# Value rows stored panel by panel, and work moved across three stage boundaries of a two-layer decoder step

## The chip, the cores and the metric

The kernel runs on one core of a Trainium2 chip. The metric is the device time of one launch in microseconds. Before the change three runs took 2804.16, 2799.79 and 2799.94 us (median 2799.94). One further execution was taken by the hardware profiler; all rows below are from it. Engines are named as in the profile: PE is TensorE's matmul, PEld its weight load, DVE is VectorE, ACT is ScalarE, POOL is GpSimd, SP is SyncE, which issues nearly all DMAs.

## The reference, cut to what matters

```python
def trunk_layer(l, x, c, samp, W):
    mod = silu(c) @ w_ada[l] + b_ada[l]
    sh1, sc1, g1, sh2, sc2, g2 = split(mod, 6)
    h = rmsnorm(x, g_norm1[l]) * (1 + sc1) + sh1
    p = h @ w_in[l] + b_in[l]
    qa, ka, va, ia, fa, oa, u, qc, kc, vc, fc = split_cols(p)
    ha = sigmoid(oa) * head_norm(mlstm(qa, ka, va, ia, fa, state))   # matrix memory, 384 wide
    hb = pool_mix(u, hist)                                           # causal averages, 256 wide
    hc = fox(qc, kc, vc, log_sigmoid(fc), paged cache)               # forgetting attention, 384 wide
    x = x + g1 * (concat(ha, hb, hc) @ w_out[l])
    h2 = rmsnorm(x, g_norm2[l]) * (1 + sc2) + sh2
    return x + g2 * (square(relu(h2 @ w_up[l])) @ w_down[l])
```

There are two layers, 1024 prompt tokens and 8 samples of 4 tokens with 2048 cached tokens each in pages of 128. Everything is float32. The keys, values and states of the new tokens are outputs too.

## The kernel before

**Tiling.** The 1056 tokens lie along the free dimension in three parts of 352 (`NCH`, `CW`); a model dimension of 1024 is eight tiles of 128 partitions (`KT`). Each float32 number is split into a high and a low float32r number, and a product of a weight tile and an activation tile is three matmuls of 128x128 by 128x352: high by high, high by low, low by high. So one part of one panel (128 output columns) is 24 matmuls. The high half of a weight panel is a cast on POOL or ACT (`split_high`, L295), the low half a subtraction on DVE (`split_low`, L300), from a raw panel that SP loads (L289).

**Stages.** A layer is three blocks, and every engine meets the others at the end of each block: the projection (21 panels in `ORDER`, with the matrix memory's units between them), the attention, and the output projection with the MLP. Each engine runs its own list of instructions in the order in which it is written; semaphores order them against each other.

**End of the projection.** SP loads page numbers of the cache, issues pages (`page_in`, L1499), waits until every product is done, issues page 5, waits until all panels are out of PSUM, and stores the values of the new tokens, three panels in one transfer (`o_v`, L783). PE does the last panels part by part (`third`, L853); `turn_heads(CH)` (L960) transposes the samples' mixture of the matrix memory between them, once DVE has normalized it. `turn_values` (L972) transposes the values for the attention, and ACT (L1169) and DVE (L1441) copy them out.

**Attention.** Units i = 0 to 23 are a pair of heads by a chunk of 128 queries; beside unit i goes a part of sample i//3, whose keys and values come from a ring of 24 pages that SP fills as pages come free. `Fb`, a broadcast of the forget sums, is written by DVE (L1831) and ACT (L1965) over the first two value panels of `F`, so the first write waits for the store `o_v`. `PT` pieces 4 and 5 lie over panels 1 and 2. PE's `new()` (L1696) needs `Fb`'s copies and the queries `Qb` that POOL lays out (L1610). ACT's first exponential (L1980) loads its function table.

**Output projection and MLP.** The mixture, eight tiles of 128x1056 in `F` (`MIX`), is split like the rest: for part 0 ACT casts the high halves into `hH` (L2257) and DVE subtracts the low halves into `hL` (`mix_low`, L2300); for parts 1 and 2 POOL casts (L2100). DVE also splits output panel 1 after the fourth subtraction. `hH` lies over the key and value panels of `F`, `hL` over the mixture itself. The matmuls of all these products stand at L307 (`part_product`).

**Across the layers.** At the end of layer 0's MLP the next layer's first norm has begun: DVE makes the low halves `aL` (L633) of parts 0 and 1. The next projection (`begun`) starts with PE's sums of squares for part 2 (L593), then panels 0 and 1 part by part, with the spread of the norm (L604) at the sixth tile.

Of the kernel before, what the change touches and what calls it, by code (L numbers as in the profile page):

```python
# [24 lines left out]
KT = DM // P  # L25
# [34 lines left out]
def trunk(nc, xT, cT, consts, suffix, params, g_final, w_first, first_params, w_ada, next_params, w_in, w_out, w_ff, state, hist, kv, lfT, pages,  # L60
# [639 lines left out]
    def projection(l):  # L700
# [12 lines left out]
        S = {n: sem(f"unit_{n}") for n in names}  # L713
        chain = sem("in_chain")
        cached, cacheable = sem("in_values_moved"), sem("in_values_turned")
        sam = lambda t, r=HA: t[0:r, SEQ:TOK].rearrange("p (b t) -> p b t", b=NB)
        pro = lambda t, r=HA: t[0:r, 0:SEQ].rearrange("p (b t) -> p b t", b=CH)
        hp = lambda h: slice(64 * (h % 2), 64 * (h % 2) + 64)
# [17 lines left out]
        with nc.Block() as block:  # L736
            @block.sync
            def _(sp):
# [38 lines left out]
                for n, page in enumerate([page_number(sp, n) for n in range(len(early))]):  # L777
                    page_in(sp, l, n, page)
                first_numbers.update({n: page_number(sp, n) for n in range(len(early), PAGES)})
                sp.wait_ge(s["done"], NCH * NPAN)  # L780
                page_in(sp, l, len(early), first_numbers[len(early)])
                sp.wait_ge(s["room"], NCH * NPAN)
                sp.dma_start(o_v[bass.ds(l, 1)].rearrange("a p b n -> (a p) b n"), F[:, VC:VC + 3, :]).then_inc(row_store, 16)  # L783
                for n in range(len(early) + 1, 2 * GP + 1):
                    page_in(sp, l, n, first_numbers[n])
                sp.wait_ge(late_store, 64)
# [59 lines left out]
            def _(pe):  # L846
# [151 lines left out]
                if begun:  # L998
                    pe.wait_ge(s["split"], 2)
                    sums(pe, 1)  # L1000
                    for part in range(NCH):
                        if part == NCH - 1:
                            pe.wait_ge(N["few"], 1)
                        for n in range(2):
                            for k in range(KT):
                                if part == NCH - 1 and n == 0:
                                    pe.wait_ge(N["low"], k + 1)
                                last = part_product(n, part, k, aH, aL)
                                if part == 0 and n == 0 and k == 5:
                                    spread(pe, 1)  # L1010
                            last.then_inc(s["done"], 1)
                else:
                    panel_pair(pe, s, N, aH, aL)
                nc.tensor.matmul(PS[:, 6, 0:3 * P], ident, con[:, CONST["head"]][:, 0:3 * P], start=True, stop=True).then_inc(ada_clean, 1)
                pe.wait_ge(ada_clean, 1)
                for n in range(2, NPAN):
                    u = n - START
                    third(n, 0)
                    conditions(3 * (n - 2))
                    if n == 6:  # L1020
                        turn_rows()
                    if 0 <= u <= CH:
                        begin(u)
                    if u == CH + 3:
                        turn_heads(CH)
                    third(n, 1)
                    conditions(3 * (n - 2) + 1)
                    if 1 <= u <= CH:
                        turn_heads(u - 1)
                    if u == CH + 2:  # L1030
                        finish(CH)
                    third(n, 2)
                    conditions(3 * (n - 2) + 2)
                    if n == 6 or n == 7:
                        pool_product(n - 6)
                    if 0 <= u < CH:
                        finish(u)
# [403 lines left out]
                    nc.vector.tensor_copy(vC[0:m, t, :], PS[0:m, (3 + t) % 8, 0:384])  # L1441

    MIX = (OA, OA + 1, OA + 2, U, U + 1, QC, QC + 1, QC + 2)
    PAIRS, QW = HC // 2, PAST // 4 + NT
    GP = 4
    STEPS = PAGES // GP
# [93 lines left out]
    def attention(l):  # L1540
# [1 line left out]
        names = ("filled", "act", "dve", "qk", "low", "exp", "inverted", "new_out", "chain", "zero", "query", "cumulated", "fill", "min", "past_exp", "pad",  # L1542
                 "past_mixed", "gap", "share", "weights", "selected", "masks", "rows")
        S = {n: sem(f"fox_{n}") for n in names}
        values_out = sem("in_rows_out")
        out_loaded, out_high, out_split = [sem(f"ff_loaded{n}") for n in range(2)], sem("ff_high"), sem("ff_split")
        lfl = [sem(f"fox_sums{i}") for i in range(3)]
        kvl = [sem(f"fox_kv{i}") for i in range(RING)]
        hp = lambda e: slice(64 * e, 64 * e + 64)
# [12 lines left out]
        with nc.Block() as block:  # L1562
# [28 lines left out]
            def _(pool):  # L1591
# [29 lines left out]
                for i in range(NU):  # L1621
                    b, part = divmod(i, 3)
                    if i == 0:
                        is_empty(pool, ("new",))
                        fill(0)
                    if part == 0:
                        pool.wait_ge(S["past_exp"], b + 1)
                        nc.gpsimd.tensor_copy(PN[:, b, NT * b:NT * b + NT], LFb[b % 3][:, QW - NT:QW]).then_inc(S["pad"], 1)
                    if part == 1 and b + 1 < NB:
                        fill(b + 1)  # L1630
                    if i in (2, CH + 2):
                        spread_rows(i // CH + 1)
                for n in range(2):
                    pool.wait_ge(out_loaded[n], 16)
                    is_full(pool, ("turned", NU - 1, n, chunks(NU - 1) - 1))
                    nc.gpsimd.tensor_copy(whi[n][:], raw[n][:]).then_inc(out_high, 1)
# [170 lines left out]
            def turned_copy(eng, copy, name, u):  # L1807
                for e in range(2):
                    for a in range(chunks(u)):
                        key = ("turned", u, e, a)  # L1810
                        if slots[index[key]][1] == name:
                            is_full(eng, key)
                            at_ = piece[u, e, a]
                            if at_ >= 6:
                                is_full(eng, ("mixed", piece_user[at_ - 6]))
                            m = min(4, units[u][1] + 1 - 4 * a)
                            copy(PT[at_ % 6][:, 0:m, :], PS[:, bank[key], 0:m * P].rearrange("p (k n) -> p k n", k=m)).then_inc(S[name], 1)

            @block.vector
            def _(dve):  # L1820
                link = chain_on(dve, S["chain"])

                def forget(j):
                    for half in range(2):
                        key = ("forget", j, 0, half)
                        is_full(dve, key)
                        if j == 0 and half == 0:
                            dve.wait_ge(values_out, 64)
                        if j and half == 0:
                            dve.wait_ge(S["low"], 2 * CH * j)  # L1830
                        nc.vector.tensor_copy(Fb[:, 0, half * 512:(half + 1) * 512], PS[:, bank[key], :]).then_inc(S["dve"], 1)  # L1831
# [98 lines left out]
                for i in range(NU + 2):  # L1930
# [17 lines left out]
                    if i < NU:  # L1948
                        dve.wait_ge(S["exp"], 2 * i + 2)
                        invert(i)  # L1950
                    if i == 0:
                        new()
                    if i == LAST:
# [10 lines left out]
            def _(act):  # L1964
                copy = lambda out, in_: nc.scalar.activation(out, in_, ACT.Copy)  # L1965

                def forget(j):
                    for half in range(2):
                        key = ("forget", j, 1, half)
                        is_full(act, key)  # L1970
                        if j == 0 and half == 0:
                            act.wait_ge(values_out, 64)
                        if j and half == 0:
                            act.wait_ge(S["low"], 2 * CH * j)
                        copy(Fb[:, 1, half * 512:(half + 1) * 512], PS[:, bank[key], :]).then_inc(S["act"], 1)
# [13 lines left out]
                def past_turned(b):  # L1989
# [3 lines left out]
                        is_full(act, ("past mixed", b - 2))  # L1993
                    copy(PTs[b % 2][:], PS[:, bank[key], :].rearrange("p (k n) -> p k n", k=GP)).then_inc(S["act"], 1)

                for i in range(NU + 2):
                    if i < NU:
                        if i % CH == 0:
# [17 lines left out]
    def out_and_mlp(l):  # L2016
# [52 lines left out]
        with nc.Block() as block:  # L2069
# [42 lines left out]
            def _(pe):  # L2112
# [80 lines left out]
                for g in range(FF_GROUPS):  # L2193
                    for j in range(0 if g else 2, KT):
                        panel(pe, s, up(g, j), hH, hL, condition_rows, fold_rows)
                    if g == last_group:
                        by_phases(1, (aH, aL), lambda part, k: pe.wait_ge(s["used"], up(g, k) + 1))
                        if last_layer:
                            late_sums(1)
                            end[1](pe, 1)  # L2200
                        continue
                    for j in range(KT):
                        if j == 0:
# [5 lines left out]
            def _(act):  # L2209
# [43 lines left out]
                                    tile_high(act, 0, k)  # L2253
                        square_part(run, ph, KT - 1)

                for k in range(KT):
                    nc.scalar.activation(hH[:, k, cut(0)], F[:, MIX[k], cut(0)], ACT.Copy).then_inc(high, 1)  # L2257
                nc.scalar.activation(SA["spare"][:], c("eps"), ACT.Sqrt)
                by_phases(0)
# [19 lines left out]
            def _(dve):  # L2279
# [83 lines left out]
                    if not final:  # L2363
                        low(dve, 0, KT - 1)

                for k in range(KT):
                    mix_low(0, k)
                    if k == 3:
                        split_low(dve, 1)
                for k in range(KT):  # L2370
                    mix_low(1, k)
                by_phases(0)
# [199 lines left out]
```

## Time and profile before

| what | value |
| --- | --- |
| median of three runs | 2799.94 us |
| profiled execution, span | 2801.3 us |
| PE busy | 2711.2 us (97%) |
| DVE, ACT, POOL busy | 1234.9, 644.0, 263.6 us |
| PE waited for the first weights, L474 | 22.7 us in 4 waits |
| PE waited for pages, L1712 | 9.1 us in 4 waits |
| PE waited for `hL`, L307 | 6.6 us in 4 waits |

The profile gives no time of the profiled execution besides its span. PE is the engine to watch: a wait on another engine counts only where PE waits behind it. TensorE's clock is granted at one of two levels, which the table of windows shows as a share of full speed: 1.00 is 2.4 GHz, 0.50 is 1.2 GHz.

### The profile page before, as it was taken

To read this page: it belongs to the slowest core of one execution; us is meant where nothing else is said; L and a number is where in the kernel's file an instruction comes from. 1 tells how busy PE (TensorE), PEld (TensorE's weight loads), DVE (VectorE), ACT (ScalarE), POOL (GpSimd) and SP (SyncE) were. 2 spreads that over 40 slices of the span, in tenths; PEclk is the share of its full clock that TensorE was granted. 3 is DMA by queue.
4 is the path that set the end of the run, shared out by engine and by line. 5 is a ranking of instruction groups with operands and counts; after the bars stand their busy time and mean duration, and the time that the engine had idled before them with its cause. 6 is when DMAs were issued, how large, how long until landed. Compare 5 with 4: busy or idle time off the path is not lost. (4 is left out here: it accounts for less than half of the span.)

```text
span 2801.3 us, 48407 instructions
## 1 busy us (share of the span) xinstructions
PE 2711.2 (97%) x20524; PEld 2531.6 (90%) x20524; DVE 1234.9 (44%) x2205; ACT 644.0 (23%) x1058; POOL 263.6 (9%) x344
## 2 busy tenths in 40 slices
PE   5999989999999999999999999899999999999998
PEld 4999976699999999999989999666999999999998
DVE  5625535557423423324457354456563243242344
ACT  4334324423101101001132442343221000000012
POOL 1101100020000000001111110001100000000010
PEclk9999999999999999999999999899999999999999
DMA  8440159731222221111134101895212111111111
GB/s 310 151 108 31 67 211 328 265 115 40 82 91 85 82 91 58 56 46 46 61 112 118 51 31 62 296 347 214 75 49 79 46 46 50 42 59 46 46 55 69
DMA packets 106873, 295.37 MB, mean 105 GB/s; under 512 B 19605, under 2 KB 32790, under 8 KB 104610
## 3 DMA queue, kind: packets, MB, share of 16 engines
q1 hardware_dynamic: 106498, 291.49, 30.6%
q8 instruction: 163, 2.67, 0.4%
q0 software_dynamic: 160, 0.79, 0.1%
q14 instruction: 52, 0.43, 0.0%
HBM read 269.61 MB, written 22.63 MB: 104 GB/s over the span
## 5 line engine op out<-in xcount | busy, mean ns | idle before, releaser
L307 PE MATMUL PS<-hH,whi 128*128 128x352 f32 x1632 | 533.9, 327 | 8.2 <-DVE hL L2300 6.6
L307 PE MATMUL PS<-hL,whi 128*128 128x352 f32 x1632 | 524.9, 322 | 0.0
L307 PE MATMUL PS<-hH,wlo 128*128 128x352 f32 x1632 | 524.5, 321 | 0.0
L307 PE MATMUL PS<-aH,whi 128*128 128x352 f32 x1344 | 439.9, 327 | 4.0 <-PEq L384 3.5
L307 PE MATMUL PS<-aL,whi 128*128 128x352 f32 x1344 | 432.8, 322 | 0.0
L307 PE MATMUL PS<-aH,wlo 128*128 128x352 f32 x1344 | 432.3, 322 | 0.0
L295 POOL CAST whi<-raw 128x1024 fp32r<-128x1024 f32 x158 | 167.1, 1058 | 1660.1 <-PE PS L307 1332.7
L307 PEld LDWEIGHTS PS<-hH,whi 128*128 128x128 f32 x1632 | 307.4, 188 | 16.9 <-issue 12.7
L307 PEld LDWEIGHTS PS<-hL,whi 128*128 128x128 f32 x1632 | 308.0, 189 | 0.0
L307 PEld LDWEIGHTS PS<-hH,wlo 128*128 128x128 f32 x1632 | 307.3, 188 | 0.0
L853 PE MATMUL PS<-aH,whi 128*128 128x352 f32 x912 | 304.6, 334 | 1.9 <-ACT F L1053 1.9
L853 PE MATMUL PS<-aH,wlo 128*128 128x352 f32 x912 | 294.9, 323 | 0.0
L853 PE MATMUL PS<-aL,whi 128*128 128x352 f32 x912 | 294.6, 323 | 0.0
L307 PEld LDWEIGHTS PS<-aH,whi 128*128 128x128 f32 x1344 | 253.8, 189 | 9.4 <-issue 4.7
L307 PEld LDWEIGHTS PS<-aL,whi 128*128 128x128 f32 x1344 | 254.3, 189 | 0.0
L307 PEld LDWEIGHTS PS<-aH,wlo 128*128 128x128 f32 x1344 | 253.6, 189 | 0.0
L300 DVE TENSOR_TENSOR wlo<-raw,whi 128x1024 fp32r<-128x1024 f32 x160 | 195.6, 1223 | 130.5 <-POOL whi L295 129.0
L2384 DVE TENSOR_TENSOR aH<-ev 128x1056 fp32r<-128x1056 f32 x64 | 84.2, 1315 | 272.1 <-ACT ev L2269 272.1
L2269 ACT ACTIVATE ev<-PS 128x1056 f32<-128x1056 f32 x64 | 67.5, 1055 | 573.0 <-PE PS L307 573.0
L853 PEld LDWEIGHTS PS<-aH,whi 128*128 128x128 f32 x912 | 172.9, 190 | 8.5 <-issue 4.2
L853 PEld LDWEIGHTS PS<-aL,whi 128*128 128x128 f32 x912 | 173.3, 190 | 0.4
L853 PEld LDWEIGHTS PS<-aH,wlo 128*128 128x128 f32 x912 | 173.0, 190 | 0.0
(369 smaller groups left out, 3633.7 us busy)
## 6 DMA issues: line engine op xcount, KB each, us to landing
KVp<-kv SPq DMA_DIRECT2D x256, 384.0 KB, 7.2
raw<-w_ff SPq DMA_DIRECT2D x128, 512.0 KB, 3.6
raw<-w_in SPq DMA_DIRECT2D x42, 512.0 KB, 3.6
wad_single<-w_ada SPq DMA_DIRECT2D x40, 512.0 KB, 3.6
wad<-w_ada SPq DMA_DIRECT2D x32, 512.0 KB, 5.6
x_spill<-x SPq DMA_DIRECT2D x2, 4224.0 KB, 14.0
wada<-w_first SPq DMA_DIRECT2D x8, 1024.0 KB, 6.8
raw<-w_out SPq DMA_DIRECT2D x16, 512.0 KB, 4.4
```

The source lines that it names most:

```text
L295: nc.gpsimd.tensor_copy(home(n)[0][:], raw[spot(n)][:]).then_inc(s["high"], 1)
L300: nc.vector.tensor_tensor(wl[:], raw[spot(n)][:], wh[:].bitcast(F32), ALU.subtract).then_inc(s["split"], 1)
L307: last = nc.tensor.matmul(PS[:, 3 * p + part, 0:CW], w[:, k, :], a[:, k, part * CW:(part + 1) * CW], start=k == 0 and w is wh and a is hig ...
L853: last = nc.tensor.matmul(PS[:, part, 0:CW], w[:, k, :], a[:, k, part * CW:(part + 1) * CW], start=k == 0 and w is whi[n % 2] and a is aH, ...
L2269: nc.scalar.activation(three(ev[n % 2][:]), banks(n % 2), ACT.Relu).then_inc(s["room"], NCH)
L2384: link(nc.vector.tensor_tensor(aH[:, j, :], t, t, ALU.mult))
```

## The change

There are five edits. The store of the values becomes three stores of one panel: two stand behind the page numbers, ahead of the wait for the last product, and the third where the single one stood; the attention's `Fb` waits for the first two only, and `PT` 4 and 5 for all three. `turn_heads(CH)` moves behind the part of the panel that it stood ahead of. Tiles 0 and 1 of the mixture, part 0, are split inside the attention, by POOL at units 18 and 20 and DVE at 20 and 22, and the split of output panel 1 moves behind the last of part 0's subtractions. ACT begins the attention with an exponential of one number. At the end of layer 0's MLP, PE does the 24 products of the next layer's panel 0, part 0, and the next projection leaves them out.

```diff
@@ projection, SP
+                def values_rows(j):
+                    sp.wait_ge(s["room"], NCH * (NPAN - 2 + j))
+                    sp.dma_start(o_v[bass.ds(l, 1), :, j].rearrange("a p n -> (a p) n"), F[:, VC + j, :]).then_inc(value_rows[j], 16)
+                values_rows(0)
+                values_rows(1)
                 sp.wait_ge(s["done"], NCH * NPAN)
                 page_in(sp, l, len(early), first_numbers[len(early)])
-                sp.wait_ge(s["room"], NCH * NPAN)
-                sp.dma_start(o_v[bass.ds(l, 1)].rearrange("a p b n -> (a p) b n"), F[:, VC:VC + 3, :]).then_inc(row_store, 16)
+                values_rows(2)
@@ projection, PE
                     sums(pe, 1)
+                    pe.sem_inc(s["done"], 1)
...
-                        for n in range(2):
+                        for n in range(0 if part else 1, 2):
...
-                                if part == 0 and n == 0 and k == 5:
+                                if part == 0 and k == 5:
                                     spread(pe, 1)
...
+                    third(n, 1)
                     if u == CH + 3:
                         turn_heads(CH)
-                    third(n, 1)
@@ attention, POOL
+                    if i in (2 * CH + 2, 2 * CH + 4):
+                        pool.wait_ge(S["low"], 4 * CH)
+                        k = (i - 2 * CH) // 2 - 1
+                        nc.gpsimd.tensor_copy(mix_tile(hH, k), mix_tile(F, MIX[k])).then_inc(mix_high, 1)
@@ attention, DVE
                         if j == 0 and half == 0:
-                            dve.wait_ge(values_out, 64)
+                            dve.wait_ge(values_out, 80)
...
                         invert(i)
+                    if i in (2 * CH + 4, 2 * CH + 6):
+                        k = (i - 2 * CH) // 2 - 2
+                        dve.wait_ge(mix_high, k + 1)
+                        nc.vector.tensor_tensor(mix_tile(hL, k), mix_tile(F, MIX[k]), mix_tile(hH, k).bitcast(F32), ALU.subtract).then_inc(mix_low, 1)
@@ attention, ACT
+                nc.scalar.activation(share[0:1, 0:1], c("eps", 1), ACT.Exp)
@@ MLP, PE, end of layer 0
+                        else:
+                            pe.wait_ge(s["split"], NP + 1)
+                            for k in range(KT):
+                                pe.wait_ge(N["low"], 2 * KT + k + 1)
+                                part_product(0, 0, k, aH, aL)
@@ output projection, ACT and DVE
-                for k in range(KT):
+                for k in range(MIXED_EARLY, KT):
                     nc.scalar.activation(hH[:, k, cut(0)], F[:, MIX[k], cut(0)], ACT.Copy).then_inc(high, 1)
...
-                for k in range(KT):
+                for k in range(MIXED_EARLY, KT):
                     mix_low(0, k)
-                    if k == 3:
-                        split_low(dve, 1)
+                split_low(dve, 1)
```

On PE, at the end of layer 0, the two branches end the block and L593 begins the next projection; `whi_65` is panel 0's high half and `dlo_92` the last down-projection panel's low half. Before:

```order
L307 MATMUL PS<-aH,dlo_92 128x352
L2069 UNCONDITIONAL_BRANCH
L845 UNCONDITIONAL_BRANCH
L593 MATMUL PS<-end_sums_491,con 32x88 x4
L593 MATMUL PS<-end_square_493,con 32x88 x4
L307 MATMUL PS<-aH,whi_65 128x352
L307 MATMUL PS<-aL,whi_65 128x352
L307 MATMUL PS<-aH,wlo_67 128x352
```

On PE at the same place, now (the three rows ahead of the branch are the last of 24 that stand behind the `dlo_92` row):

```order
L307 MATMUL PS<-aH,whi_65 128x352
L307 MATMUL PS<-aL,whi_65 128x352
L307 MATMUL PS<-aH,wlo_67 128x352
L2090 UNCONDITIONAL_BRANCH
L850 UNCONDITIONAL_BRANCH
L593 MATMUL PS<-end_sums_491,con 32x88 x4
L593 MATMUL PS<-end_square_493,con 32x88 x4
L307 MATMUL PS<-aH,whi_66 128x352
```

Panel 0's part 0 has moved ahead of the block's end, and panel 1 (`whi_66`) is the first product behind the sums.

On DVE, at the end of the attention and the start of the output projection; `wlo_67` and `wlo_68` are the low halves of output panels 0 and 1. Before:

```order
L1960 TENSOR_TENSOR wlo_67<-raw_63,whi_65 128x1024
L1925 COPY F<-PS 128x3x32
L1562 UNCONDITIONAL_BRANCH
L2278 UNCONDITIONAL_BRANCH
L2300 TENSOR_TENSOR hL<-F,hH 128x352 x4
L300 TENSOR_TENSOR wlo_68<-raw_64,whi_66 128x1024
L2300 TENSOR_TENSOR hL<-F,hH 128x352 x12
```

On DVE at the same place, now:

```order
L1980 TENSOR_TENSOR wlo_67<-raw_63,whi_65 128x1024
L1941 COPY F<-PS 128x3x32
L1571 UNCONDITIONAL_BRANCH
L2304 UNCONDITIONAL_BRANCH
L2326 TENSOR_TENSOR hL<-F,hH 128x352 x6
L300 TENSOR_TENSOR wlo_68<-raw_64,whi_66 128x1024
L2326 TENSOR_TENSOR hL<-F,hH 128x352 x8
```

Two subtractions have gone from the block's start into the attention, and the split of panel 1 stands behind six of them instead of behind four.

On SP, at the end of the projection, where the page numbers have been loaded; `KVp_570` is page 5. Before:

```order
L1492 ISA x2
L1499 ISA
L1499 DMA KVp_570<-kv 128x768
L783 DMA o_v<-F 128x3168
L1499 ISA
L1499 DMA KVp_571<-kv 128x768
```

On SP at the same place, now:

```order
L1499 ISA x2
L783 DMA o_v<-F 128x1056 x2
L1506 ISA
L1506 DMA KVp_570<-kv 128x768
L783 DMA o_v<-F 128x1056
L1506 ISA
L1506 DMA KVp_571<-kv 128x768
```

Two thirds of the store stand ahead of page 5, and SP issues two DMAs more than before.

## Rows read from the trace of the kernel before

**Rows 1.** The page's first lines: span, then busy time of each engine.

```profile
span 2801.3 us, 48407 instructions
...
PE 2711.2 (97%) x20524; PEld 2531.6 (90%) x20524; DVE 1234.9 (44%) x2205; ACT 644.0 (23%) x1058; POOL 263.6 (9%) x344
```

**Rows 2.** Waits of PE: line, releaser; us in total, times, longest.

```profile
PE PS L1712 <- DMA KVp<-kv: 9.1, 4, 4.3
...
PE PS L307 <- DVE hL L2300: 6.6, 4, 2.7
...
PE PS L1696 <- DVE Fb L1831: 2.0, 1, 2.0
...
PE PS L960 <- DVE headss L1367: 1.3, 2, 0.7
PE PS L1696 <- POOL Qb L1610: 1.3, 1, 1.3
```

**Rows 3.** Timeline at the layer boundary: start, us, instruction [idle before <-releaser].

```profile
1437.04 0.94 DVE L633 SCALAR_TENSOR_TENSOR aL<-end_wide,mod,aH 128x704 fp32r<-128x704 f32 x1
1438.89 0.52 PE L593 MATMUL PS<-end_sums,con 128*32 128x88 f32 x8 [3.91 <-DVEq L1379]
...
1449.06 4.04 SPq L289 DMA_DIRECT2D raw<-w_in  x1
...
1462.69 1.04 POOL L295 CAST whi<-raw 128x1024 fp32r<-128x1024 f32 x1 [7.24 <-PE PS L307]
```

**Rows 4.** Windows: us, busy of PE, PEld, DVE, ACT, POOL (instructions), clock, DMA, GB/s.

```profile
1439.00:1445.00 6.00, 6.00 (x34) 5.54 (x34) 0.70 (x1) 0.33 (x1) 0.85 (x1) 0.53 0.97 382
567.50:574.30 6.80, 6.08 (x21) 5.48 (x20) 6.80 (x12) 2.32 (x5) 3.51 (x4) 0.50 1.03 404
574.40:582.00 7.60, 7.60 (x49) 7.60 (x48) 1.34 (x4) 0.00 (x0) 5.25 (x10) 1.00 0.35 137
558.00:561.00 3.00, 1.37 (x21) 1.07 (x20) 2.52 (x7) 0.94 (x3) 2.07 (x2) 1.00 0.26 107
```

**Rows 5.** DMA issues from 1438 to 1460: KB each, us to landing.

```profile
raw<-w_in SPq DMA_DIRECT2D x2, 512.0 KB, 7.0
```

**Rows 6.** Timeline from attention to output projection, layer 0.

```profile
565.66 2.89 DVE L2300 TENSOR_TENSOR hL<-F,hH 128x352 fp32r<-128x352 f32 x4 [1.04 <-ACT hH L2257]
568.47 1.49 DVE L300 TENSOR_TENSOR wlo<-raw,whi 128x1024 fp32r<-128x1024 f32 x1
...
566.54 0.40 PE L307 MATMUL PS<-hH,whi 128*128 128x352 f32 x1 [2.68 <-DVE hL L2300]
...
574.37 0.32 PE L307 MATMUL PS<-hH,whi 128*128 128x352 f32 x1
```

**Rows 7.** The same in layer 1.

```profile
1944.93 2.89 DVE L2300 TENSOR_TENSOR hL<-F,hH 128x352 fp32r<-128x352 f32 x4 [1.04 <-ACT hH L2257]
...
1952.26 0.32 PE L307 MATMUL PS<-hH,whi 128*128 128x352 f32 x1
```

**Rows 8.** Timeline of DVE and POOL late in layer 0's attention.

```profile
538.49 1.09 DVE L1842 CUSTOM_DVE_ANT_0 Trow<-Fb,PS 128x896 f32<-128x896 f32 x1 [1.17 <-PE PS L1662]
...
546.62 0.19 POOL L1628 COPY PN<-LFb 128x4 f32<-128x4 f32 x1 [18.24 <-ACT LFb L1986]
```

**Rows 9.** Timeline from projection to attention, both layers: the store, `Qb`, `Fb`, the table, page waits.

```profile
385.15 0.35 SPq L783 DMA_DIRECT2D o_v<-F  x1
...
392.64 0.47 POOL L1610 COPY Qb<-F 64x32 f32<-64x32 f32 x2
...
392.66 1.29 DVE L1831 COPY Fb<-PS 128x512 f32<-128x512 f32 x2 [4.05 <-DMA o_v<-F]
...
393.75 1.28 ACT L1980 ACT_TABLE_LOAD   x1
...
424.75 0.87 PE L1712 MATMUL PS<-KVp,Qb 128*32 128x128 f32 x12 [3.31 <-DMA KVp<-kv]
...
1804.27 1.08 PE L1712 MATMUL PS<-KVp,Qb 128*32 128x128 f32 x16 [4.34 <-DMA KVp<-kv]
```

More of the change, by code:

```diff
@@ L715, in projection @@
         cached, cacheable = sem("in_values_moved"), sem("in_values_turned")
+        value_rows = (row_store, row_store, pool_store)
         sam = lambda t, r=HA: t[0:r, SEQ:TOK].rearrange("p (b t) -> p b t", b=NB)
@@ L1443, in trunk @@
     MIX = (OA, OA + 1, OA + 2, U, U + 1, QC, QC + 1, QC + 2)
+    MIXED_EARLY = 2
     PAIRS, QW = HC // 2, PAST // 4 + NT
@@ L1544, in attention @@
         S = {n: sem(f"fox_{n}") for n in names}
-        values_out = sem("in_rows_out")
+        values_out, last_values_out = sem("in_rows_out"), sem("in_pool_out")
         out_loaded, out_high, out_split = [sem(f"ff_loaded{n}") for n in range(2)], sem("ff_high"), sem("ff_split")
+        mix_high, mix_low = sem("out_mix_high"), sem("out_mix_split")
+        mix_tile = lambda t, k: t[:, k, 0:CW]
         lfl = [sem(f"fox_sums{i}") for i in range(3)]
@@ L1813, in turned_copy @@
                             at_ = piece[u, e, a]
+                            if at_ in (4, 5):
+                                eng.wait_ge(values_out, 80)
+                                eng.wait_ge(last_values_out, 64)
                             if at_ >= 6:
@@ L1971, in forget @@
                         if j == 0 and half == 0:
-                            act.wait_ge(values_out, 64)
+                            act.wait_ge(values_out, 80)
                         if j and half == 0:
```

## The prediction, made before the changed kernel was run

> **What bounds the kernel now.** I read the page first, then PE's waits, then the timeline around each wait that the change touches, and last the windows for TensorE's clock. PE is busy for 97% of the span [rows 1], so an edit pays only where it fills or shortens one of PE's idle stretches, or where it keeps the clock at full level in a stretch behind one. The waits that the five edits aim at are few: PE waited for `hL` for 6.6 us in four waits, for `Fb` 2.0, for the samples' normalized heads 1.3 in two, and for pages 9.1 [rows 2]. The longest single one is at the layer boundary: 3.91 us ahead of the sums [rows 3].
>
> The clock adds to these. After the idle at the layer boundary the window 1439 to 1445 has a granted clock of 0.53, and after the idle at the output projection 567.5 to 574.3 has 0.50 [rows 4], the level of 1.2 GHz; 574.4 to 582 has 1.00, that of 2.4 GHz. The same 128x352 matmul costs 6.08/21 = 0.29 us in the one and 7.60/49 = 0.155 us in the other (0.159 between neighbours in a dense run). So each of them done at half clock costs 0.13 us more.
>
> **The change part by part.** The layer boundary (one place). Before, PE's last old product ends at 1438.89 - 3.91 = 1434.98 and PE idles until the sums. DVE's last low half, that of tile 7, ends at 1437.04 + 0.94 = 1437.98, and the sums come 0.91 later, which I take as the price of the meeting of the engines and of the clearing between two blocks [rows 3]. Now 24 products stand in that idle stretch: 24 x 0.159 = 3.82 us, from 1434.98 to 1438.80. Only tile 7 could wait: its three products come due at 1434.98 + 21 x 0.159 = 1438.3, after 1437.98. PE is then the last at the meeting, by 0.82, and the sums begin at about 1439.7. The new idle is about 0.9 us. Two things are won behind it: the 24 products are gone from the projection, 3.82 us at full clock, and the 18 products between sums and spread, which ran at half clock before, run at full clock: 18 x (0.293 - 0.159) = 2.4. Less the 0.82, that is 3.82 + 2.41 - 0.82 = 5.4 us. If the clock halves all the same, 3.0.
>
> What is late next there: SP starts its list 0.82 later, and the load of panel 2, issued at 1449.06 [rows 3] and some 7.0 us on its way [rows 5], lands at about 1456.9 instead of 1456.1. POOL's cast of it waited for PE until 1462.69 [rows 3], and would now be due 5.4 us earlier, at 1457.3. Transfer and demand nearly meet; I cost it at 0, and at 1 us at most.
>
> Attention to output projection (two places). Before, PE waits 2.68 us for the first `hL` in layer 0 (as long in layer 1) and then runs at the pace of DVE, 2.89/4 = 0.72 us a tile, and of the half clock; the second panel starts at 574.37 in layer 0 [rows 6] and at 1952.26 in layer 1 [rows 7]. Now tiles 0 and 1 are ready, PE starts right behind the meeting of the engines, and DVE's six remaining subtractions run from the same start: 565.66 + 6 x 0.72 = 570.0. The split of panel 1, moved behind them, takes 1.49 [rows 6] and ends at 571.5; it is now the last thing that panel 1 waits for. 574.37 - 571.5 = 2.9 us are won. In layer 1: 1944.93 + 4.34 + 1.49 = 1950.8, so 1952.26 - 1950.8 = 1.5. Both together 4.4. This supposes full clock: PE would be busy two thirds of the time (three matmuls, 0.48, in each 0.72). The row 558 to 561, where PE was busy 1.37 of 3.00 us and the clock stayed at 1.00 [rows 4], is the nearest one, and I go by it. At half clock a tile costs 0.88 and panel 1 also runs partly at that level; I bound the two places from below by 2.4.
>
> What this adds in the attention hides: each subtraction (0.5 to 0.72 us) stands ahead of a reduction for which DVE waits, 1.17 us at the first of the two places, and POOL's two casts stand in an idle of 18.24 us that ends at 546.62 [rows 8]. If the cover were gone, each would cost its 0.72: four of them, 2.9 us.
>
> Projection to attention (two places). The move of `turn_heads` removes a wait of 0.68 and one of 0.66 [rows 2]. In layer 0 PE and, behind its transposes, ACT's copies are last at the end of the block, so the block ends 0.7 earlier. In layer 1 SP is the last, held by the transfers that it issues; I give it 0.1. The earlier store frees `Fb`, for which DVE waited 4.05 us [rows 9] and PE 2.0. PE's `new()` needs POOL's `Qb` too, which in layer 1 is what it waited for, 1.3 [rows 2]; in layer 0 the last two copies of `Qb` begin at 392.64, 0.47 for the pair, and those of `Fb` at 392.66 [rows 9], so that only some 0.3 goes. The table, 1.28 us of ACT [rows 9], comes off ACT's chain. But at step 3 of the pages PE waits 3.31 in layer 0 and 4.34 in layer 1, for transfers that SP issues in its own time from the start of the block [rows 9]: what PE gains ahead of them it waits there. I take 0.7 + 0.3 + 0.1 = 1.1 for all of it. From below: two more issues in each layer ahead of page 5, at 0.35 each [rows 9], would push both pages and SP's end by 0.7 a layer: 1.1 becomes -1.4. From above: if the pages came early enough, 2.0 of `Fb`, 1.28 of the table, and both heads' waits would be won, 4.6.
>
> Here a rule of the Trainium skill speaks against the change. Its page "DMA: Bandwidth & Descriptors", section "Anatomy of one DMA — SWDGE (gpsimd) path", gives each DMA about 2.0 us that don't shrink with its size, so that three stores cost 4.0 us more than one. The trace has only the one store: issued at 385.15, `Fb` follows at 392.66 [rows 9]. With 4.0 us on the queue in each layer the sum would be 10.9 - 1.1 - 8.0 = 1.8 us; I don't take it: SP was free again 0.35 us after the issue [rows 9], and the transfers behind the store ran beside it.
>
> The sum: 5.4 + 4.4 + 1.1 = 10.9 us. The span is 2801.3, and the profile shows nothing of what lies around it; the median of the runs is 1.4 below the span, so I take the sum off the median: 2799.94 - 10.9 = 2789.0.
>
> **The rivals.**
> 1. The clock falls all the same, at the boundary after an idle of 0.9 us and at the output projection after 1.3 us. For it: the stretches behind the long idles ran at 0.53 and 0.50 [rows 4]. Against it: the idles there were 3.91 and 2.68, and the sparse stretch 558 to 561 stayed at 1.00. Sum 3.0 + 2.4 + 1.1 = 6.5, time 2793.4. The Trainium skill, "TensorE: Matmul & The Clock Gate", Part 1, says that the clock follows how busy PE has been lately; by that rule both outcomes are open at PE's two thirds.
> 2. The value stores hold SP up: both pages and the meeting come later by two issues of 0.35 a layer, and nothing is won there. For it: pages are what PE waits for most. Sum 5.4 + 4.4 - 1.4 = 8.4, time 2791.5.
> 3. The early tiles are hidden anyway: panel 2 of the output projection is loaded and split in time of its own, and PE waits there for what it gained. Sum 5.4 + 1.1 = 6.5, time 2793.4. Against it: PE's rows show no wait behind the four [rows 2].
> 4. Slower: DVE stops at its new wait for POOL's cast. If the cast for unit 20 came only behind POOL's copy at 546.62 [rows 8], DVE would stand ahead of the reduction that began at 538.49, PE behind it, for 8.1 us and the copy, cast and subtraction behind it (0.2 and twice about 0.7), 9.7 in each layer: 19.4 - 10.9 = 8.5 us slower, 2808.4. It decides whether the cast runs before or after 546.62; in the order of POOL's instructions it stands before that copy, which speaks against it.
> 5. More than forecast: the earlier transfers shorten the page waits too, up to the upper bound of that part, 3.5 more: 2785.5.
>
> **How the numbers follow.** Forecast 0.42, rival 1 0.22, rival 2 0.11, rival 3 0.07, rival 4 0.03, rival 5 0.15. A measurement of this kernel can tell about 0.2%, 5.6 us, from no change: below 2794.3 is faster. The forecast and rivals 2 and 5 lie there by more than 2 us (0.68); rivals 1 and 3 lie 0.9 under it, so I give half of their 0.29 to faster and half to no change: 0.82 with rounding, 0.15 and 0.03. The range runs from 2784.5, a little beyond rival 5, to 2796.5, the worse side of rivals 1 and 3 with a lost cover of 2.9; it leaves out rival 4 and tails.
>
> **What would show it.** In the profile after: the idle ahead of the sums at the boundary falls from 3.91 to about 0.9, and the window behind them has a clock of 1.00 (0.5 means rival 1). PE's wait for `hL` falls from 6.6 to under 2, and the second output panel begins about 6.4 us after the meeting of the engines in both layers. The wait for the heads is gone, that for `Fb` too. The page waits of step 3 stay at 3 to 4.5 us; if they shrink, rival 5; if they grow by 0.7, rival 2. No wait of DVE on POOL's `hH` in the attention; one of several us is rival 4. The prediction is wrong if PE waits for panel 2 at the layer boundary, or if the page waits move by more than 1 us.

## The result, and the profile after

The changed kernel takes 2796.52 us (median of 20 runs, 2792.22 to 2801.15) against 2801.94 us before (20 runs, 2797.24 to 2806.86): a ratio of 0.9984, 95% interval 0.9977 to 0.999, or 4.5 us faster (2.8 to 6.4); the two medians by themselves differ by 5.4. The forecast was 10.9 us, so that less than half of it came. The time lies 0.02 us above the range's end of 2796.5, and that range was counted from 2799.94, the median of three runs, 2.0 below that of the 20.

The profiled execution after has a span of 2799.3 us, and it is the slowest of its 20, so the two spans differ by 2.0 us only. Single executions of one kernel differ by more than the whole gain. The main stages are therefore compared below over the profiles of several kernels.

PE's waits in the kernel after (line, releaser; us in total, times, longest), which answer to [rows 2]:

```profile
PE PS L1725 <- DMA KVp<-kv: 12.9, 7, 4.2
...
PE PS L1659 <- POOL row_spread L1605: 5.8, 2, 4.1
...
PE PS L307 <- DVE olo L300: 2.6, 2, 1.3
...
PE PS L1709 <- POOL Qb L1619: 2.5, 2, 1.8
PE PS L307 <- PEq L1571: 2.4, 2, 1.4
...
PE PS L593 <- DVEq L1385: 0.9, 1, 0.9
...
PE PS L307 <- DVE wlo L300: 0.7, 1, 0.7
```

The waits for `hL` (6.6; the meeting of the engines, 2.4 in two waits for PEq L1571, is left of them), for `Fb` (2.0) and for the samples' normalized heads (1.3) are gone, and the 3.91 at the layer boundary is 0.9. But there are others in their place. `row_spread` is the first thing of POOL in the attention's block, so a wait for it tells of the meeting of the engines at the end of the projection, and a long one of a late meeting. Before it was:

```profile
PE PS L1646 <- POOL row_spread L1596: 3.1, 2, 1.7
```

The waits for pages were 9.1. The wait for `olo`, the low half of output panel 2, is new, and where PE waited for `Fb` it now waits for POOL's `Qb`, 2.5 us in the two layers together.

The layer boundary after, in the timeline (start, us, instruction, idle before) and in windows (us, busy of PE, PEld, DVE, ACT, POOL, clock, DMA, GB/s), which answer to [rows 3, 4]:

```profile
1439.98 0.36 PE L593 MATMUL PS<-end_sums,con 128*32 128x88 f32 x8 [0.88 <-DVEq L1385]
```

```profile
1434.00:1440.00 6.00, 5.12 (x36) 4.80 (x35) 4.25 (x9) 2.32 (x5) 0.04 (x1) 1.00 0.00 0
1440.00:1445.00 5.00, 4.86 (x45) 4.20 (x46) 1.19 (x2) 0.34 (x1) 0.94 (x1) 1.00 0.91 356
```

The idle is 0.88 us and the clock behind it 1.00, as the prediction had worked out for this step.

The start of the output projection in layer 0, on PE, DVE and POOL, which answers to [rows 6]:

```profile
567.22 0.40 PE L307 MATMUL PS<-hH,whi 128*128 128x352 f32 x1 [1.44 <-PEq L1571]
573.36 0.43 PE L307 MATMUL PS<-hH,whi 128*128 128x352 f32 x1 [0.67 <-DVE wlo L300]
586.49 0.43 PE L307 MATMUL PS<-hH,ohi 128*128 128x352 f32 x1 [1.34 <-DVE olo L300]
...
583.23 2.07 DVE L2326 TENSOR_TENSOR hL<-F,hH 128x352 fp32r<-128x352 f32 x2
585.22 1.21 DVE L300 TENSOR_TENSOR olo<-raw,ohi 128x1024 fp32r<-128x1024 f32 x1
...
578.58 1.04 POOL L295 CAST ohi<-raw 128x1024 fp32r<-128x1024 f32 x1 [6.35 <-DMA raw<-w_out]
579.56 4.08 POOL L2121 CAST hH<-F 128x352 fp32r<-128x352 f32 x8
583.59 1.33 POOL L295 CAST ohi<-raw 128x1024 fp32r<-128x1024 f32 x1
```

PE starts 1.44 us behind its last work instead of 2.68, and panel 1 begins 6.1 us behind that start, as forecast. Then comes what the forecast left to rival 3: PE is at panel 2 by 585.15 and waits 1.34 us for its low half. DVE makes it behind two subtractions that took 2.07 us together, and beside them POOL was casting. In the kernel before POOL had ended by then, the pair took 0.95, and the split of panel 2 (`olo`) came behind it:

```profile
577.74 3.41 POOL L2100 CAST hH<-F 128x352 fp32r<-128x352 f32 x8
581.09 1.04 POOL L295 CAST ohi<-raw 128x1024 fp32r<-128x1024 f32 x1
...
584.01 0.95 DVE L2300 TENSOR_TENSOR hL<-F,hH 128x352 fp32r<-128x352 f32 x2
584.88 1.22 DVE L300 TENSOR_TENSOR olo<-raw,ohi 128x1024 fp32r<-128x1024 f32 x1
```

That split ended at 586.10, and PE began panel 2 at 586.15 (in layer 1 at 1963.95 and 1964.01). So there was no wait before, and no slack either: whatever lengthens DVE's chain there is a wait of PE.

POOL's list there hangs on the transfer of panel 2 (the 6.35 us that it waits), which SP issues behind the first part of x at the block's start and which doesn't move with PE.

The end of the projection in layer 1 after, on SP, ACT and PE:

```profile
1757.82 0.83 SPq L783 DMA_DIRECT2D o_v<-F  x2
1758.85 0.63 SPq L1506 DMA_DIRECT2D KVp<-kv  x1
1759.52 1.20 SPq L783 DMA_DIRECT2D o_v<-F  x1
1760.91 3.98 SPq L1506 DMA_DIRECT2D KVp<-kv  x5
...
1760.29 0.48 ACT L1175 ACTIVATE vC<-PS 32x384 f32<-32x384 f32 x1 [0.16 <-PE PS L977]
1763.90 1.28 ACT L2016 ACT_TABLE_LOAD   x1 [3.13 <-PEq L737]
...
1764.36 1.64 PE L1659 MATMUL PS<-forget_parts,row_spread 38*128 38x512 f32 x3 [4.10 <-POOL row_spread L1605]
```

ACT has copied the last values at 1760.77 and then idles 3.13 us for the meeting. SP is still issuing: two stores, page 5, the third store, which took 1.20 us to issue, and three pages. PE waits 4.10 us; it had 1.74 in this place before, where SP's rows were:

```profile
1762.97 0.34 SPq L1499 DMA_DIRECT2D KVp<-kv  x1
1763.36 0.43 SPq L783 DMA_DIRECT2D o_v<-F  x1
1763.98 4.37 SPq L1499 DMA_DIRECT2D KVp<-kv  x4
```

Slow issues stand there too: pages 7 and 8 took 1.42 and 1.08 us. From the issue of page 5 to the end of that of page 8 SP needed 4.22 us before and 4.57 now, so the third store and what is slow behind it add 0.35. The larger addition is the 1.03 us from the first of the two early stores to page 5, on an SP that is already behind PE.

### The profile page after: what moved, and what is told of

It is laid out like the page before. It is cut to its first block and busy times, and to the rows that moved or that the text cites. A ratio compares the mean times of both kernels' runs of the same rounds, so it can differ in the third digit from the quotient of the medians.

```text
span 2799.3 us, 48419 instructions
## 1 busy us (share of the span) xinstructions
PE 2708.5 (97%) x20524; PEld 2528.5 (90%) x20524; DVE 1240.5 (44%) x2205; ACT 643.1 (23%) x1056; POOL 265.3 (9%) x348
## 5 line engine op out<-in xcount | busy, mean ns | idle before, releaser
L858 PEld LDWEIGHTS PS<-aL,whi 128*128 128x128 f32 x912 | 173.3, 190 | 0.4
```

The source lines that it names most:

```text
L858: last = nc.tensor.matmul(PS[:, part, 0:CW], w[:, k, :], a[:, k, part * CW:(part + 1) * CW], start=k == 0 and w is whi[n % 2] and a is aH, ...
```

## The experiments

Each kernel ran on the chip beside the kernel before; a ratio is to that one, with its 95% interval. 1 us is 0.036%.

**The parts alone.** The first kernel has only the 24 products at the end of layer 0's MLP.

```diff
+                            pe.wait_ge(s["split"], NP + 1)
+                            for k in range(KT):
+                                pe.wait_ge(N["low"], 2 * KT + k + 1)
+                                part_product(0, 0, k, aH, aL)
```

> The kernel before with one edit of the change, the 24 products of the next layer's panel 0, part 0, ahead of the block's end. The forecast: 5.4 us faster (about 0.19%). The rival, by which SP's list of pages paces layer 1's attention, so that time won ahead of it is partly waited off at the pages: the boundary gains 5.4 to 5.7 us in the trace up to the end of layer 1's projection, and 1.5 to 3 us of it are gone by the end of that attention, so 2.5 to 4 us faster in all.

Measured: 0.9984 (0.9976 to 0.9993), 4.5 us faster. From panel 2 of layer 0's output projection to the transposes of the values in layer 1, its profile has 1171.3 us against 1177.1 before, 5.8 less. Over all profiles of this study that stretch is 1171.1 us with the edit (eight, 1169.1 to 1172.2) and 1176.3 without (six, 1173.7 to 1177.1). The next attention (here and below from the first product with `row_spread` to the last one ahead of the output projection) took 173.3 us against 175.0 before and 173.0 and 173.1 in two other kernels without the edit, so the profile shows nothing waited off there. By the stage the forecast stands for this part and the rival falls; the time alone, with its interval of 2.0 to 6.7 us, allows both.

The second has only the two tiles in the attention, with the later split of panel 1.

> The kernel before with one edit of the change, two mixture tiles split in the attention and panel 1's split moved behind the six others. The forecast: 4.4 us faster. The rival, by which panel 2 of the output projection now is what PE waits for: each layer wins 2.9 or 1.5 us at panel 1 and gives 1.3 back at panel 2, where PE waits for DVE's low half; 1.8 us faster in all, with a new wait of PE for olo of 1.2 to 1.4 in each layer.

Measured: 0.9998 (0.9989 to 1.0006), no difference that can be told; the 4.4 lie outside the interval, the rival's 1.8 inside. Its waits on PE:

```profile
PE PS L307 <- DVE olo L300: 2.5, 2, 1.3
...
PE PS L307 <- DVE wlo L300: 1.1, 2, 0.5
```

The wait for `hL` is gone and 2.5 us for `olo` are there, as the rival said.

The third has only the three edits at the projection's end: the stores, the heads, the exponential.

> The kernel before with three edits of the change: value rows stored in three, the heads turned a part later, the exponential ahead of the attention. The forecast: 1.1 us faster. The rival, by which SP's two more issues and its stalls behind the third store make it the last at the end of the projection: the wait for row_spread grows by about 0.3 us in layer 0 and by 2 us in layer 1, and the whole is 0 to 2 us slower.

Measured: 1.0011 (1.0003 to 1.002), 3.1 us slower. Its waits:

```profile
PE PS L1717 <- DMA KVp<-kv: 10.9, 6, 3.5
PE PS L1651 <- POOL row_spread L1601: 7.7, 2, 4.5
```

Here the forecast had the wrong sign, and the loss is above the rival's upper end of 2 us, though its interval (0.8 to 5.6) holds that too. The late meeting alone is 4.6 us more than before in this execution, of which the moved heads win back 1.3.

These were then taken apart. The fourth has only the three stores, the fifth only the heads and the exponential.

> The kernel before with one edit of the change, the values stored in three transfers. If the stores cost the time that the three edits at the attention's start cost together (3 us slower), this one is 2 to 4 us slower, with PE's waits for row_spread at 4.5 to 7.7 us instead of 3.1. If the moved heads or the exponential cost it, this one is within 1 us of before.

Measured: 1.0006 (0.9996 to 1.0015), 1.7 us slower, but the interval holds no change; `row_spread` 5.5 us, pages 11.1.

> The kernel before with two edits of the change, the heads turned a part later and the exponential ahead of the attention. If the stores cost the time, this one is 0 to 1.3 us faster than before and the waits for row_spread stay near 3 us. If the earlier start of PE at the end of the projection only lengthens the waits, it is the same as before.

Measured: 1.0001 (0.9991 to 1.001); `row_spread` 3.4 us, pages 8.7. The traces put the late meeting with the stores, and the heads' 1.3 us don't show in the time, whose interval could hide them. By time alone the two can't be told apart.

**Panel 2 of the output projection.** The changed kernel, with SP's load of panel 2 ahead of x:

```diff
-                load_x(0)
                 for n in range(2, AHEAD):
...
                     load(sp, n)
+                    if n == 2:
+                        load_x(0)
```

> The changed kernel with one more edit: SP loads panel 2 of the output projection's weights ahead of the first half of x instead of behind it. If that panel's landing (11 us behind the block's start) is what puts POOL's casts beside DVE's last two subtractions ahead of panel 2, POOL is done before them, the pair takes 0.95 us instead of 2.07, PE's two waits for olo of 1.3 us go, and the kernel is 2.6 us faster than the changed one. If DVE is bound by the residual ahead of it, nothing changes.

Measured: 0.9975 (0.9965 to 0.9985), 7.0 us faster than before, 2.5 more than the change itself, as expected, though the two intervals overlap. No wait for `olo` is left, and on POOL and DVE it looks like this:

```profile
573.35 2.03 POOL L295 CAST ohi<-raw 128x1024 fp32r<-128x1024 f32 x1
575.33 5.78 POOL L2122 CAST hH<-F 128x352 fp32r<-128x352 f32 x8
582.26 1.04 POOL L295 CAST ohi<-raw 128x1024 fp32r<-128x1024 f32 x1 [1.16 <-DMA raw<-w_out]
...
584.20 0.95 DVE L2327 TENSOR_TENSOR hL<-F,hH 128x352 fp32r<-128x352 f32 x2
```

POOL no longer waits for panel 2, it is done with the mixture at 581.1, and DVE's pair is back at 0.95. The stretch from the attention's end to panel 2, over all profiles of this study (a place is one layer of one profile):

| kernels | places | mean us | from, to |
| --- | --- | --- | --- |
| without the two early tiles | 12 | 21.31 | 20.88, 22.35 |
| with them | 6 | 20.67 | 20.21, 21.09 |
| with them, panel 2 ahead of x | 10 | 19.33 | 18.94, 19.47 |

So the edit was worth 0.64 us a layer, and 1.98 where the transfer is out of its way; the forecast had 2.2. Up to panel 1 the early tiles win 2.0 us a layer as well (9.51 us without them, 7.51 with them), so what went missing went at panel 2.

**The stores and SP's list.** With panel 2 ahead of x, first the single store again, then the three stores with pages 6 to 8 issued in the attention's block:

> The changed kernel with panel 2 of the output projection loaded ahead of x, and the values stored in one transfer again, where the single store stood. If the two additional stores are what makes SP the last at the projection's end, PE's waits for row_spread fall from 3.7 us in the kernel with panel 2 ahead of x to about 3, the wait for the store at Fb comes back (2 us in layer 0), and the kernel is 1 to 3 us faster than that one, 8 to 10 faster than before. If the stores are innocent (the moved heads or the exponential cost the time), it stays at 7.

Measured: 0.9964 (0.9951 to 0.9977), 10.1 us faster than before, against 7.0 with three stores; the intervals overlap. The expected sign did not come: PE's waits for `row_spread` rose from 3.7 to 4.8 us instead of falling to 3, with one store only. So the stores aren't all that makes SP late.

> The changed kernel with panel 2 ahead of x, and pages 6 to 8 issued by SP behind the end of the projection's block instead of ahead of it. If SP's stalls on those pages hold the meeting of the engines, the waits for row_spread fall below 3 us in sum (from 3.7 to 5.8) and the attention of layer 1 starts 1 to 2.5 us earlier behind the projection; whether that lasts depends on the pages: if SP's list paces the attention, the page waits grow by as much and the time stays within 1 us.

Measured: 0.9979 (0.997 to 0.9989). `row_spread` fell to 2.6 us, so what SP still had to issue was what made the meeting late. But the time is 5.9 us below before and not better than the 7.0 with those pages ahead. Its two attentions took 176.3 and 176.2 us, the longest pair but one: what PE won at the start was lost inside. The page waits didn't grow, as the expectation would have had it where SP's list paces the attention; they were 8.9 us against 12.0. TensorE's clock stood at 0.50 for 37.5 us of the two attentions, against 30.7.

How late SP already is decides what the additional stores cost. SP issues its first early page 8.6 to 11.1 us ahead of PE's first transpose of the values, and this differs from place to place in kernels with one and the same list. The time from that transpose to the first `row_spread` product, in us, one number a place, for places with like starts:

| SP's first early page ahead of the first transpose | one store | three stores |
| --- | --- | --- |
| 9.4 us, heads as before | 4.58, 4.91 | 5.71, 6.16 |
| 8.6 to 8.7 us, heads moved | 5.05, 5.10, 6.06 | 6.40, 6.41, 7.27, 7.62 |
| 10.2 to 10.3 us, heads moved | 4.60, 4.62, 4.62 | 4.79, 4.82, 4.83, 5.05, 5.29, 5.32 |

Where SP starts late, the two additional stores cost 1.2 to 1.5 us a layer at the meeting; where it starts early, 0.4. The moved heads bring PE 0.7 earlier to an SP that comes no earlier, so that their gain turns into waiting there (4.58 and 4.91 without them, 5.05 to 6.06 with them, all with one store). Why SP's start differs stays open.

Behind the meeting, over the kernels with SP's list otherwise as it was, the attention took 173.98 us with one store (10 places, 172.96 to 175.91) and 175.63 with three (8 places, 174.55 to 177.72). The places overlap, and with 1.1 us at the meeting (4.87 and 6.01 on average) the difference would come to 5.6 us for the two layers, more than either measured one: 1.7 for the stores alone, 3.1 between the kernels with panel 2 ahead of x. The traces point the same way as the times; the size is not shown.

**What paces the attention.** SP loads sixteen page numbers in a row, one by one, ahead of sixteen pages. The next pair leaves these loads out and reads pages 5 to 15 of the first sample again and again, as many bytes, in place of each sample's own.

```diff
-                        numbers = {n: page_number(sp, n) for m in range(i, min(i + STEPS, NB * STEPS)) for n in pages_of(m)}
+                        numbers = {n: first_numbers[5 + n % 11] for m in range(i, min(i + STEPS, NB * STEPS)) for n in pages_of(m)}
```

> The changed kernel without SP's loads of page numbers in the attention: the pages behind the first 24 steps are read from pages 5 to 15 of the first sample, as many bytes as before, so that the output of the samples is another. Each load takes 0.55 us of SP, 8.8 a sample. If SP's list paces the attention, PE's page waits (12.9 us in the changed kernel) fall below 5 us and the kernel gets 8 to 12 us faster. If the transfers' bandwidth sets the waits, it changes by less than 3.

Measured: 0.994 (0.9928 to 0.9953), 16.8 us below before.

> The kernel before without SP's loads of page numbers in the attention (the same pages instead as in the run just before). It says what the change is worth where SP doesn't pace the attention: if pages swallowed what the change won ahead of them, the difference between this one and the changed kernel without the loads is 8 to 11 us, near the forecast; if the change itself wins no more, it is 4 to 6.

Measured: 0.9957 (0.9944 to 0.997), 12.0 us below before. PE's waits for pages, first of the changed kernel, then of the one before, both without the loads:

```profile
PE PS L1725 <- DMA KVp<-kv: 0.5, 1, 0.5
```

```profile
PE PS L1712 <- DMA KVp<-kv: 2.6, 3, 1.2
```

With the same bytes to move, the page waits go when SP's loads go, so they come from SP's list and not from the number of bytes. Nor did the other pages land sooner: 7.6 us behind their issue (median) without the loads in the kernel before, 7.2 with them. Part of the gain is the clock: it stood at 0.50 for 30.7 us of the two attentions before and for 17.1 without the loads, in the changed kernel for 34.4 and 20.5. The attentions take 167.8 and 168.4 us after, 168.8 and 169.7 before: without the pacing the changed kernel's are the shorter ones by about 1 us, and with it they were the longer ones (175.5 and 177.7 against 174.1 and 175.0 in the two profiles). That 1 us is what it loses at the meeting: counted from the first transpose of the values, the two layers take 347.6 us in either. The change is worth 4.8 us more than the kernel before in this pair by the ratios, with intervals that overlap, so the 8 to 11 didn't come: the wait for panel 2 (3.2 us in `olo`) and the late meeting (5.1 us in `row_spread`) are still in it.

**A version that is better than both.** SP's numbers four at a time, each step's ahead of its pages; panel 2 ahead of x; one store:

```diff
-                    if (i - RING) % STEPS == 0:
-                        numbers = {n: page_number(sp, n) for m in range(i, min(i + STEPS, NB * STEPS)) for n in pages_of(m)}
+                    numbers = {n: page_number(sp, n) for n in pages_of(i)}
```

> The changed kernel with panel 2 ahead of x, the values stored in one transfer, and SP loading the page numbers four at a time, each step's ahead of that step's pages, instead of sixteen at a time. SP's work stays the same, but pages of the first steps are issued some 6 us earlier. If the waits for pages come from the blocks of 8.8 us in which SP issues none, they fall from 9.7 us to under 4 and the kernel is 14 to 17 us faster than before. If SP's whole time a sample is the bound, it stays at 10.

Measured: 0.9954 (0.9939 to 0.9969), 2787.87 us, 12.9 us faster than before. Yet the page waits stayed at 9.7 us in eight waits, so the blocks of loads were not the whole: in layer 1 its attention still took 176.5 us, in layer 0 171.8.

> As the run with the numbers by step, but with the values stored in three transfers as in the changed kernel. If the additional stores cost time through SP's late arrival at the end of the projection, this one is 1 to 3 us slower than the one with the single store; if they cost it only where pages pace the attention, both are alike.

Measured: 0.9963 (0.9951 to 0.9976), 2.5 us slower than with one store by the ratios and 0.8 by the medians, with intervals that overlap; `row_spread` 3.8 us against 2.9, page waits 5.5. Which half of that expectation holds can't be told from it.

## Why the prediction was wrong, point by point

**The layer boundary, 5.4 us: right.** The idle fell to 0.88, the clock stayed at 1.00, panel 2 of the projection was not waited for, the part alone measured 4.5 (2.0 to 6.7), 5.8 in the stage's length, 5.2 over all profiles. This is the mechanism as predicted, and not luck.

**Attention to output projection, 4.4 us: the term was mis-sized.** Panel 1 began where it was forecast. The step that failed is the end of the sum at panel 1: I took it that panel 2 keeps its place relative to PE, and gave the opposite (rival 3) 0.07, because PE's rows showed no wait behind the four. They showed no slack either: panel 2's low half was ready 0.05 us ahead of PE. DVE's pair ahead of it moves with PE (the residual that it follows starts 8.8 us behind panel 1's first product in both kernels), but POOL's eight casts of the mixture don't: they follow the transfer of panel 2, which starts with the block. PE's earlier arrival brought the pair beside these casts, and it took 2.07 us instead of 0.95. The term measured 1.3 in the stage's length for both layers together, and 4.0 with the transfer moved.

The full clock that this term supposed held in only four of the 16 places with early tiles. In the other 12 the clock was at 0.50 for part of the stretch between PE's first product and panel 1. It made no difference: panel 1 began 7.1 to 7.6 us behind the attention's end in all 16, and in 14 of them PE waited there for the split, so DVE set it and not PE. That the sum held up to panel 1 therefore says nothing for its clock. Rival 1's condition came true here and cost nothing. In layer 1 of the profiled execution the half-speed stretch had begun before the attention's block ended, in the small products of its last units:

```profile
1938.00:1948.20 10.20, 9.15 (x70) 9.08 (x71) 7.21 (x14) 3.91 (x8) 5.19 (x8) 0.50 0.37 127
```

In layer 0 the window 567.2 to 573.3 had 1.00 behind an idle of 1.44 us, with PE busy for 5.48 of 6.10. The Trainium skill, "TensorE: Matmul & The Clock Gate", Part 1, lets the clock follow PE's recent activity; the two layers show one level each.

**Projection to attention, 1.1 us: the wrong sign.** The step that failed is "the block ends 0.7 earlier" in layer 0 and "I give it 0.1" in layer 1. I counted the additional stores at two issues of 0.35 and kept that as the lower bound of -1.4. It is rival 2 that happened, at more than its price: where SP starts its list late, the additional stores brought it to the meeting 1.2 to 1.5 us later in a layer, not 0.7, and PE's gain at the heads became waiting there. In layer 1 of the profiled execution the meeting was 2.4 us later than before, counted from the transposes (7.27 against 4.91). In place of +1.1 the three edits together measured -3.1 (-5.6 to -0.8). The Trainium skill, "DMA: Bandwidth & Descriptors", section "Anatomy of one DMA — SWDGE (gpsimd) path", has about 2.0 us for each DMA on that path, which is POOL's; these stores are SP's. By that price the sum would have been 9.1 us lower than I had it, and the measured step is about 4.2 lower. Where the loss arises in the trace is SP's list and the meeting, not the store's landing, since `Fb` no longer waited.

**Page waits stay at 3 to 4.5 in step 3:** they did (4.18 in layer 0, 4.05 in layer 1). But others came beside them: the whole is 12.9 instead of 9.1, in seven waits instead of four. A move of more than 1 us was what I had named as a sign that the prediction is wrong. In layer 1:

```profile
1794.91 0.86 PE L1725 MATMUL PS<-KVp,Qb 128*32 128x128 f32 x24 [0.91 <-DMA KVp<-kv]
1799.82 1.51 PE L1725 MATMUL PS<-KVp,Qb 128*32 128x128 f32 x24 [4.05 <-DMA KVp<-kv]
1901.68 0.86 PE L1725 MATMUL PS<-KVp,Qb 128*32 128x128 f32 x24 [1.81 <-DMA KVp<-kv]
```

I had read step 3 as the one place where pages hold PE. The runs without number loads show that SP's list costs PE more than that place: the attentions got 10.7 us shorter in the kernel before, whose page waits in all were 9.1.

**The slower rival** didn't happen: there is no wait of DVE for POOL's casts in the attention that PE sees.

What stays open: the parts alone sum to 2.0 us faster (4.5 + 0.6 - 3.1), the whole is 4.5, and the intervals of 1 us and more to each side allow both; and by time alone the loss isn't settled between the stores and the two other edits. How much the stores cost behind the meeting, and why SP's start differs from place to place, is open too.

## What to carry to other kernels

Work that filled the busiest engine's idle stretch ahead of a block's end paid in full here, and by the prediction's sum (3.0 and 2.4 us) nearly twice, as it also kept the clock up. Work that only lets that engine arrive earlier pays as far as the next thing that is timed from somewhere else: follow it past the wait that goes to the first instruction whose chain starts at a transfer or at another engine's list, and price that. Where the profile shows no wait, look how much slack there is; here it was 0.05 us. An issuing queue that loads addresses and transfers by itself for a whole stage is an engine like the others: count its list before adding to it, and look whether it is ahead of the others or behind them where you add. And where single executions differ by twice the effect, compare a stage over several profiles.

## What the runs showed of the hardware

SP's issue of a DMA is not a constant. At the end of the projection most took 0.33 to 0.43 us, but the third value store took 1.14 to 1.20 in every profile that has it, and in the kernel before, with one store, pages 7 and 8 took 1.42 and 1.08 in layer 1. A load of a page number takes SP 0.55 us, more than most issues. The same 128x352 subtraction on DVE took 3.56/8 = 0.45 us alone, 0.72 beside POOL's casts at the block's start and 2.07/2 = 1.03 beside them later on, and POOL's casts of the same size 0.43 (3.41/8) in the kernel before and 0.72 (5.78/8) where DVE worked beside them.
